# One more seven-product unit in every second gate/up half, and raw slots freed at their last reader

## The edit

Halves 1, 3, 5 and 7 of each block get unit 5 as a sixth seven-product unit. Its activation sums S1, S2 and S4 are made in half 0 and kept in three small tiles (`xs`). `unit_used` now goes up at the last matmul that reads the raw slot's parts (after M3, or M5 or M1 in the first unit of a half) and no longer at the last matmul of the unit; a new semaphore `t_used` counts the ends of seven-product units, for those who wait for the sums' buffers. `pair_used` stays for B12 in other than the first unit of a half.

```diff
-    SEVEN = [(2, 4, 6)] + [(0, 2, 3, 4, 6)] * (HALVES - 1)
+    SEVEN = [(2, 4, 6)] + [(0, 2, 3, 4, 5, 6), (0, 2, 3, 4, 6)] * TURN + [(0, 2, 3, 4, 6)]
...
+    for name in ("S1", "S2", "S4"):
+        FORM[5, name] = len(FORMS)
+        FORMS.append(FORM[5, name])
...
-        def two_back(f, q, p):
-            n = seven_place(q, p) - 2
-            c = max(c for c in range(HALVES) if first_seven[c] <= n)
-            return unit_count(f, (q[0], c), SEVEN[c][n - first_seven[c]])
+        def t_freed(f, q, p):
+            return seven_count(f, q, p) - 2
...
-                        if old[1] >= 0 and seven(old, r):
-                            sync.wait_ge(pair_used, seven_count(f, old, r))
+                        if old[1] >= 0 and seven(old, r) and not emptied_first(old, r):
+                            sync.wait_ge(pair_used, pair_used_count(f, old, r))
...
             def sums_hi(f, q, p):
                 u = seven_sem(q, p)
                 if seven_place(q, p) > 1:
-                    act.wait_ge(unit_used, two_back(f, q, p))
+                    act.wait_ge(t_used, t_freed(f, q, p))
...
                 half_hi(f, q, 5)
+                if seven(q, 5):
+                    sums_hi(f, q, 5)
                 if q[1] == 0:
-                    form_hi_of(f, 7, 8, 9)
+                    form_hi_of(f, 7, 8, 9, 10, 11, 12)
...
                 if seven_place(q, p) > 1:
-                    dve.wait_ge(unit_used, two_back(f, q, p))
+                    dve.wait_ge(t_used, t_freed(f, q, p))
...
                 if c == 0:
-                    sums_of_unit_3(f)
+                    sums_of_unit(f, 3)
+                    sums_of_unit(f, 5)
                 half_sums(f, q, 4)
                 half_lo(f, q, 4)
                 sums_lo(f, q, 4)
+                if seven(q, 5):
+                    half_sums(f, q, 5)
                 half_lo(f, q, 5)
+                if seven(q, 5):
+                    sums_lo(f, q, 5)
...
                     if end:
                         last.then_inc(bank_done, 1)
+                    elif first and c == 0:
+                        last.then_inc(unit_used, 1)
...
-                    three(bank(M5), form("S1"), *raw_of(B12), emptied, False).then_inc(pair_used, 1)
+                    three(bank(M5), form("S1"), *raw_of(B12), emptied, False
+                          ).then_inc(unit_used if emptied else pair_used, 1)
...
-                three(bank(M3), form("S4"), *raw_of(B22), emptied, False)
+                last = three(bank(M3), form("S4"), *raw_of(B22), emptied, False)
+                if not first:
+                    last.then_inc(unit_used, 1)
...
                 last = three(bank(M7), form("D1"), *sum_of(V3), first, end)
-                last.then_inc(unit_used, 1)
+                last.then_inc(t_used, 1)
```

More of the change, by code:

```diff
@@ L192, in hybrid_block_kernel @@
         sb("region", [P, (region_at - first + region_size) // 4])
+        xs_at = (nc.sbuf_base + 31) // 32 * 32
+        sb("xs_space", [P, 2, P])
         def at(name, shape, offset, dt=f32):
@@ L224, in hybrid_block_kernel, with made_form @@
         xT_at, gpost_at = ring_at + 3 * ring, resid_at + 4 * TOK * D
+        xs = [over(f"xs{n}", [P, 2, P], f32r, (gpost_at + 4 * 3 * W, gpost_at + 4 * 3 * W + 8 * P, xs_at)[n]) for n in range(3)]
+        xs32 = [over(f"xs32_{n}", [P, 2, P], f32, (gpost_at + 4 * 3 * W, gpost_at + 4 * 3 * W + 8 * P, xs_at)[n]) for n in range(3)]
+        def made_form(n):
+            if n < FORM[5, "S1"]:
+                return xf32[:, FORMS[n], 1], xf[:, FORMS[n], 0], xf[:, FORMS[n], 1]
+            m = n - FORM[5, "S1"]
+            return xs32[m][:, 1], xs[m][:, 0], xs[m][:, 1]
         xg = over("xg", [P, NF_D, 4, 2, P], f32r, xT_at)
@@ L346, in hybrid_block_kernel @@
         unit_raw = [sem(f"unit_raw{n}") for n in range(4)]
-        pair_raw = {p: sem(f"pair_raw{p}") for p in SEVEN[1]}
-        unit_sum = {p: sem(f"unit_sum{p}") for p in SEVEN[1]}
+        pair_raw = {p: sem(f"pair_raw{p}") for p in sorted(set(SEVEN[1] + SEVEN[2]))}
+        unit_sum = {p: sem(f"unit_sum{p}") for p in sorted(set(SEVEN[1] + SEVEN[2]))}
         pair_used = sem("pair_used")
@@ L353, in hybrid_block_kernel @@
         t_hi_done, t_lo_done = sem("t_hi_done"), sem("t_lo_done")
+        t_used = sem("t_used")
         bank_done = sem("bank_done")
@@ L448, in raw_count, with emptied_first, pair_used_count @@
                          sum(halves) * f + sum(halves[:q[1]]) + sum(raw_loads(q[1], p)))
-        def two_back(f, q, p):
-            n = seven_place(q, p) - 2
-            c = max(c for c in range(HALVES) if first_seven[c] <= n)
-            return unit_count(f, (q[0], c), SEVEN[c][n - first_seven[c]])
+        def t_freed(f, q, p):
+            return seven_count(f, q, p) - 2
+        def emptied_first(q, p):
+            return q[1] > 0 and p == SEVEN[q[1]][0]
+        def pair_used_count(f, q, p):
+            counted = [[r for r in SEVEN[c] if not (c and r == SEVEN[c][0])] for c in range(HALVES)]
+            n = [len(x) for x in counted]
+            return turns(q, sum(n[1:1 + TURN]), sum(n) * f + sum(n[:q[1]]) + counted[q[1]].index(p) + 1)
         BLOCKS = [(0, 0), (0, 1), (1, 0), (1, 1), (0, 2), (0, 3), (1, 2), (1, 3)]
@@ L826, in form_hi_of @@
                     act.wait_ge(form_sum, NF * f + n + 1)
-                    sc.copy(xf[:, FORMS[n], 0], xf32[:, FORMS[n], 1]).then_inc(form_hi, 1)
+                    form, hi, lo = made_form(n)
+                    sc.copy(hi, form).then_inc(form_hi, 1)
             FORMS_AT = {GP + 5: (0, 1), GP + 6: (2,), GP + 7: (3,)}
@@ L908, in half_steps @@
                 if last:
-                    act.wait_ge(unit_used, unit_count(f, q, 2))
+                    act.wait_ge(t_used, seven_count(f, q, 2))
                     hidden_hi(f, 0)
@@ L1232, in fourth_sum, with sums_of_unit @@
                                  xf32[:, FORM[0, "S2"]:FORM_END:6, 1], ALU.subtract).then_inc(form_sum, 1)
[L1234 to L1244, removed]
+            def sums_of_unit(f, p):
+                base = NF * f + (7 if p == 3 else 10)
+                first = FORM[p, "S1"] if p == 5 else 7
+                s1, s2, s4 = (made_form(first + n)[0] for n in range(3))
+                dve.wait_ge(form_sum, base)
+                ve.tensor_tensor(s1, x32[:, 2 * p + 1, part(1)], x32[:, 2 * p, part(1)], ALU.add).then_inc(form_sum, 1)
+                dve.wait_ge(form_sum, base + 1)
+                ve.tensor_tensor(s2, s1, x32[:, 2 * p + 1, part(0)], ALU.subtract).then_inc(form_sum, 1)
+                dve.wait_ge(form_sum, base + 2)
+                ve.tensor_tensor(s4, x32[:, 2 * p, part(0)], s2, ALU.subtract).then_inc(form_sum, 1)
             def form_lo_of(f, *ns):
@@ L1248, in form_lo_of @@
                     dve.wait_ge(form_hi, NF * f + n + 1)
-                    if n in (4, 5, 7, 8):
+                    if n in (4, 5, 7, 8, 10, 11):
                         dve.wait_ge(form_sum, NF * f + n + 2)
-                    ve.tensor_tensor(xf[:, FORMS[n], 1], xf32[:, FORMS[n], 1], xf[:, FORMS[n], 0].bitcast(f32),
-                                     ALU.subtract).then_inc(form_lo, 1)
+                    form, hi, lo = made_form(n)
+                    ve.tensor_tensor(lo, form, hi.bitcast(f32), ALU.subtract).then_inc(form_lo, 1)
             FORMS_AT = {GP + 5: (0, 1), GP + 6: (2,), GP + 7: (3,)}
@@ L1303, in bank_sums @@
                         dve.wait_ge(evac, lin(q, EVAC, base + 1))
-                        dve.wait_ge(unit_used, unit_count(f, q, LAST_SEVEN))
+                        dve.wait_ge(t_used, seven_count(f, q, LAST_SEVEN))
                         ins = ve.tensor_tensor(e[2], e[1], bank(M7), ALU.subtract)
@@ L1351, in half_steps @@
                 if c == 0:
-                    form_lo_of(f, 7, 8, 9)
+                    form_lo_of(f, 7, 8, 9, 10, 11, 12)
                 half_sums(f, q, 6)
@@ L1829, in form @@
                     n = FORM[p, name]
-                    return xf[:, n, 0], xf[:, n, 1]
+                    return made_form(n)[1:] if p == 5 and name[0] == "S" else (xf[:, n, 0], xf[:, n, 1])
                 def raw_of(b):
```

## The computation

```python
D_MODEL, SEQ, D_FF = 2048, 256, 5632
def swiglu(x, w_gate, w_up, w_down):
    return (jax.nn.silu(x @ w_gate) * (x @ w_up)) @ w_down
...
    f = swiglu(rmsnorm(h, ffn1_pre_g[l]), ffn1_w_gate[l], ffn1_w_up[l], ffn1_w_down[l])
    h = h + 0.5 * rmsnorm(f, ffn1_post_g[l])
    ...                      # w_in, convolutions, RG-LRU, w_out
    f = swiglu(rmsnorm(h, ffn2_pre_g[l]), ffn2_w_gate[l], ffn2_w_up[l], ffn2_w_down[l])
    h = h + 0.5 * rmsnorm(f, ffn2_post_g[l])
```

## Baseline

| | |
|---|---|
| median of three runs | 1731.5 us |
| span of the profiled execution | 1727.3 us |
| TensorE matmul (PE) busy | 1714.9 us, 99% |
| VectorE (DVE) busy | 1470.9 us, 85% |
| ScalarE (ACT) busy | 1012.5 us, 59% |
| GpSimd (POOL) busy | 242.4 us, 14% |
| mean DMA rate | 220 GB/s |
| chain that ended last | PE 93%, DVE 3%, DMA 2% |

### Profiler output for the unedited kernel

One profiled execution on the slowest core, in us unless ns is written; L12 is line 12 of the kernel. 1 busy time (PEld: TensorE's weight loads), 2 busy tenths in 40 slices (PEclk: granted clock), 3 DMA queues, 4 the chain that ended last, 5 costly groups with the idle time before them and its releaser, 6 DMA issues.

```text
span 1727.3 us, 21170 instructions
## 1 busy us (share of the span) xinstructions
PE 1714.9 (99%) x7708; PEld 1416.2 (82%) x7708; DVE 1470.9 (85%) x1319; ACT 1012.5 (59%) x969; POOL 242.4 (14%) x188
## 2 busy tenths in 40 slices
PE   9999999999999999999999999999999999999998
PEld 7888888888888888888888888888888888888886
DVE  6999999999989888755686558999999999989787
ACT  6665666556656545756654447555666565655454
POOL 4222222222000000000000006222222222000000
PEclk9999999999999999999999999999999999999999
DMA  7788888887767667675565557788878787577665
GB/s 235 233 242 231 234 245 231 239 231 230 232 198 235 208 213 249 184 231 172 170 195 171 198 179 250 225 239 234 234 229 251 227 244 224 200 220 230 207 201 207
DMA packets 150951, 380.26 MB, mean 220 GB/s; under 512 B 12748, under 2 KB 14932, under 8 KB 150100
## 3 DMA queue, kind: packets, MB, share of 16 engines
q1 hardware_dynamic: 134996, 350.33, 61.6%
q0 software_dynamic: 15840, 28.84, 10.7%
q10 hardware_dynamic: 32, 0.01, 0.0%
HBM read 374.94 MB, written 4.19 MB: 219 GB/s over the span
## 4 chain that ended last, share of the span: by engine, by line
PE 93%; DVE 3%; DMA 2%; issue 1%; ACT 1%; POOL 0%; DVEq 0%; SPq 0%; ACTq 0%; POOLq 0%
PE ps L1818 22%; PE ps L1820 22%; PE ps L1819 22%; PE ps L1705 8%; PE ps L1707 8%; PE ps L1706 8%; DMA u_raw<-in_ffn_w_up 1%; PE ps L1813 1%; DVE u_lo L1270 1%; DMA d_raw<-in_ffn_w_down 1%; PE ps L2028 1%; DVE w_lo L1132 0%; PE ps L1747 0%; PE ps L2040 0%; DVE tsum L1285 0%
## 5 line engine op out<-in xcount | busy, mean ns | idle before, releaser
L856 ACT CAST u_hi<-u_raw 128x2048 fp32r<-128x2048 f32 x160 | 306.0, 1913 | 186.4 <-DMA u_raw<-in_ffn_w_up 94.1
L1270 DVE TENSOR_TENSOR u_lo<-u_raw,u_hi 128x2048 fp32r<-128x2048 f32 x142 | 325.2, 2290 | 11.5 <-ACT u_hi L856 1.2
L1132 DVE TENSOR_TENSOR w_lo<-raw,w_hi 128x1024 fp32r<-128x1024 f32 x158 | 198.6, 1264 | 130.6 <-ACT w_hi L744 128.4
L744 ACT CAST w_hi<-raw 128x1024 fp32r<-128x1024 f32 x160 | 166.9, 1051 | 134.6 <-PE ps L1707 111.9
L1021 ACT CAST d_hi<-d_raw 128x2048 fp32r<-128x2048 f32 x80 | 153.0, 1913 | 127.8 <-DMA d_raw<-in_ffn_w_down 66.7
L1818 PE MATMUL ps<-u_hi,xT_hi 128*128 128x512 f32 x576 | 224.4, 390 | 0.0
L1820 PE MATMUL ps<-u_hi,xT_lo 128*128 128x512 f32 x576 | 224.3, 389 | 0.0
L1819 PE MATMUL ps<-u_lo,xT_hi 128*128 128x512 f32 x576 | 224.1, 389 | 0.0
L863 ACT CAST t_hi<-tsum 128x1536 fp32r<-128x1536 f32 x96 | 142.6, 1485 | 96.0 <-DVE tsum L1285 94.6
L1487 DVE TENSOR_TENSOR d_lo<-d_raw,d_hi 128x2048 fp32r<-128x2048 f32 x80 | 182.9, 2288 | 14.4 <-ACT d_hi L1021 11.0
L1818 PE MATMUL ps<-d_hi,hT_all 128*128 128x512 f32 x460 | 179.3, 390 | 1.0 <-DVE d_lo L1487 1.0
(11 more groups left out here) (212 smaller groups left out, 3196.4 us busy)
## 6 DMA issues: line engine op xcount, KB each, us to landing
d_raw<-in_ffn_w_down SPq DMA_DIRECT2D x50, 1024.0 KB, 5.4
raw<-in_w_in SPq DMA_DIRECT2D x80, 512.0 KB, 3.7
u_raw<-in_ffn_w_gate SPq DMA_DIRECT2D x34, 1024.0 KB, 5.3
u_raw<-in_ffn_w_up SPq DMA_DIRECT2D x30, 1024.0 KB, 5.1
u_raw<-in_ffn_w_up SPq DMA_DIRECT2D x100, 256.0 KB, 4.3
u_raw<-in_ffn_w_up SPq DMA_DIRECT2D x50, 512.0 KB, 3.7
u_raw<-in_ffn_w_gate SPq DMA_DIRECT2D x92, 256.0 KB, 4.0
u_raw<-in_ffn_w_gate SPq DMA_DIRECT2D x46, 512.0 KB, 3.7
```

What stands on the lines that cost most here:

```text
L744: sc.copy(w_hi[:, s], raw[:, s]).then_inc(hi_ready, 1)
L856: sc.copy(unit(u_hi, p), unit(u_raw, p)).then_inc(unit_hi, 1)
L1132: ve.tensor_tensor(w_lo[:, s], raw[:, s], w_hi[:, s].bitcast(f32), ALU.subtract).then_inc(lo_ready, 1)
L1270: ve.tensor_tensor(unit(u_lo, p), unit(u_raw, p), unit(u_hi, p).bitcast(f32), ALU.subtract).then_inc(unit_lo, 1)
```

## Timing with the edit

New time over old: 1.0213, so slower.

The changed kernel took 1767.2 us (median of 4 runs, 1765.78 to 1768.56), the kernel before 1731.0 us beside it: a ratio of 1.0213, interval 1.0195 to 1.0231. That is 36.3 us slower, where 10 us slower was forecast and 1749 us was the upper end of the range.

The account below looks back on a forecast made before the run. TensorE bound the kernel narrowly before, VectorE after the change. Of 9 us added a block, 5 to 6 us are seen (about 4 us by another route); two blocks give +8 to +12 us, 1741 us, range 1733 to 1749 us.

Parts of the forecast that it names:

- VectorE would set the pace in the halves with six such units: After the change VectorE needs 83.6 us, TensorE 80.6 us: about 2.3 us more for each two halves.
- 3.8 us of new work a unit: VectorE's three added operations for each new seven-product unit: 0.80, 1.23 and 1.75 us.
- only 1.4 us of VectorE's idle time a pair could not be filled: Over two halves, short gaps between VectorE's dependent operations add about 1.4 us (an estimate) to 78.4 us busy.
- VectorE could slip 3 to 4 us in each block before TensorE stands still: VectorE's lag can grow 3 to 4 us, so 5 to 6 us of 9 us are seen in each block.
- helps transfers and ScalarE, which are not what VectorE waits for: Raw slots freed earlier help transfers and ScalarE but not VectorE's waits; no time was put on it.
- 18 us for both blocks: VectorE's added time before the slip: 9 us in each block, from four pairs of halves at about 2.3 us.
- TensorE's saved matmuls, 5.3 us: Three matmuls fewer in each of eight units, 0.66 us a unit, if nothing else sets the pace.

## Afterwards

### Why the forecast had the right sign and too small a size

**What set the outcome.** The change cost 36.3 us (1731.0 to 1767.2) through two parts, each of which slows the kernel by itself. The sixth seven-product unit alone took it to 1754.2 us, 25 us above the kernel before. A pair of halves, one up and one gate, took 82.2 us before; VectorE, the second limit of these stages, was idle for 3.1 us of it. The unit adds 3.3 us to VectorE's busy time and takes next to none of that idle time away, so a pair grows by 3.2 us. The early release of the raw slots alone took the kernel to 1748.4 us, 19 us above. In the first unit of a half it lets the three large blocks of unit 4 (768 KB) be requested beside the DMA on GpSimd's queue that adds one weight block of unit 3 onto another (256 KB, the accumulating DMA). VectorE waits for that DMA, and it took 7.0 us instead of 4.4 us to land. With that one load put back to where it was, the kernel with the release took 1734.4 us, so 14 of the 19 us are this collision.

**That VectorE would set the pace in the halves with six such units: right.** With the sums of the new unit and their high and low parts made for 32 of 512 columns only, the changed kernel fell from 1767.2 to 1747.8 us. With unit 4's load held back as well it took 1738.7 us, against 1754.2 us for the sixth unit at full width with the old release. So 15.5 to 19.4 us are the added work of making the sums.

**3.8 us of new work a unit: right.** The three operations still take 0.78, 1.23 and 1.75 us in the mean. VectorE's busy time rose by 3.3 us a pair; part of the difference is that the records overlap (an operation of 1.75 us is followed by the next after 1.67 us).

**That only 1.4 us of VectorE's idle time a pair could not be filled: wrong.** The forecast counted short gaps between operations and took VectorE's waits as room for new work. The gaps it had about right: VectorE was idle for 3.1 us a pair, of which the listed waits make some 1.6 us. But the waits were no room, and with the sixth unit alone 3.0 us of idle time stay. Its waits come at fixed places: unit 3's sums at the start of an up half wait for the slot that unit 7 holds, then for a load and for the accumulating DMA, and unit 4's sums wait for one of two buffers (0.99 us before, 1.16 us with the sixth unit alone). Behind them, where the new work comes, VectorE had no such idle time to give.

**That VectorE could slip 3 to 4 us in each block before TensorE stands still: wrong.** With the sixth unit alone the first pair of the first block took 86.66 us against 82.11 us, and the next ones 85.69, 85.13 and 85.48 us: every pair pays in full from the first on. The forecast had 18 us for both blocks before it took off this slip, and 10 to 12 us after. Without the slip, and with none of the idle time taken as room, 3.3 us in each of eight pairs give 26 us; 25 us were measured. So the slip and the idle time are errors of about equal size, some 7 us each.

**That the earlier release "helps transfers and ScalarE, which are not what VectorE waits for": wrong, and priced at nothing where it cost 13 us on top of the sixth unit (1754.2 to 1767.2) and 19 us alone.** The forecast took a wait marked "issue" as no wait for a transfer. In the kernel before VectorE had six such waits, 4.3 us in all, before the first operation of the sums. Five of the six end as the accumulating DMA of unit 3 lands: one issued at 186.13 took 5.0 us to land, and VectorE went on at 191.16. And an earlier load is not only earlier, it also competes with what is in flight beside it: the same 256 KB took 4.4 us to land with the large load requested 1.8 us behind, and 7.0 us with it 0.2 us behind. The Trainium skill, page "DMA: Bandwidth & Descriptors", section on queues, rings and completion order, says that each DMA engine takes turns between the queues that it has work for, whole packets at a time. The two landing times agree with that, though no run here shows the turns themselves. With the accumulating DMA of unit 3 left out of the up halves, the changed kernel took 1752.3 us, 15 us less.

The misjudged sixth unit and the unpriced release were each enough to leave the range, whose upper end was 1749 us: the sixth unit alone took 1754.2 us, and the forecast of 1741 us with the release's 13 us added is 1754 us.

**TensorE's saved matmuls, 5.3 us: never seen.** Even with the new unit's sums all but left out and the collision gone, the kernel took 1738.7 us, 8.4 us above the kernel before. What costs these 8.4 us and the 5.3 us saved stays open. The trace shows one candidate, which was not tested: five seven-product units in a row on two buffers of sums. VectorE waits at unit 6's sums until TensorE has ended unit 4, has 16 us of work from there to the bank sums, and TensorE waits 0.55 us for those. The other candidates are the work left in the unit made for 32 columns (VectorE busy for 79.6 us a pair against 79.1 us) and the some 4 us that the release cost beyond unit 4's load.

**What the parts add up to.** Release alone 19 us and sixth unit alone 25 us make 44 us; together 36 us were measured. They overlap where VectorE's longer work hides some of the wait for unit 3: with the release alone VectorE has nine waits marked "issue" between 80 and 480 us, two of them in gate halves and two at unit 6, and in the changed kernel five, all at unit 3 of up halves.

### What to carry to other kernels

Before work is moved onto the second-busiest engine, look at whether its idle time can be used where the new work comes: a wait that recurs at one place in every round, for a slot, a transfer or a buffer, is not slack. Before a buffer is freed earlier, look at which transfers will then start beside each other, and whether a small one that others wait for is among them; here holding one large load back by some 2 us brought 14 us of 1748.4 us. Read a recurring wait without a named releaser by the code's own list of waits at that line.

### What the runs showed of the hardware

The landing time of unit 3's accumulating DMA (256 KB, from GpSimd's queue) goes with the start of the next two loads on the other queue (768 KB). Where the first of them was requested 0.8 us or more behind it (all 72 such halves of four kernels), it landed 4.2 to 6.1 us after its issue, in 67 of them within 5.4 us. Where they came 0.54 to 0.59 us and 1.1 us behind it (18 halves), it took 5.7 to 6.1 us, and where the first came at most 0.3 us behind it or before it (34 halves), 6.6 to 8.3 us.

VectorE's first sum after the bank sums took 1.21 to 1.25 us in 31 of the 36 halves read in the kernels before and after (1.02 to 1.89 us in the others), where the same 128x512 operation takes 0.69 us elsewhere. Each of the 36 started beside GpSimd's own low parts and ended about 0.55 us after them, however long the overlap was, so it made little headway beside them. The bank sums, which read one operand from PSUM, took 0.68 us beside the same work of GpSimd. The Trainium skill, page "GPSIMD Engine Reference", key points, says that GpSimd shares its SBUF interfaces with VectorE, with contention for VectorE's operations with two SBUF inputs; these rows agree.
